# Gate products: gated rows by one compare-and-multiply per token, every second step in two fp32r passes

## The edit

The compare with the second key and the multiplication by the gate, one operation each for four tokens, become one operation per token, with the key and the gate as per-partition scalars. In odd steps the gate is split into an fp32r high part and the rest, the one-hot matrix is written as fp32r (into the free tile `masked`), and each product is two fp32r passes that add up in PSUM. Two operations ahead of the steps split all gates. The rings of four buffers become two of two.

```diff
@@ -325,17 +325,17 @@
                         ("decay_rows", [P, P], F32), ("two_hot_low", [P, 32], F32)]),)),
                 lambda: over([("goH", [P, 8, S], F32R), ("goL", [P, 8, S], F32R), ("gg", [P, 8, S], F32)]))))))
         B.update(over([("rows", [P, 4, D], F32), ("idx", [P, P], U32), ("row_gates", [P, P], F32), ("dots", [P, P], F32),
-                       ("row_weights", [P, P], F32), ("slots", [P, 3, DN], F32), ("i12", [P, 8, 2, 16], U32),
-                       ("cv", [P, 8, 16], F32), ("ci", [P, 8, 16], U32)], (
+                       ("row_weights", [P, P], F32), ("slots", [P, 3, DN], F32)], (lambda: over([("gate_lo", [P, DN], F32)]), lambda: over([
+                       ("i12", [P, 8, 2, 16], U32), ("cv", [P, 8, 16], F32), ("ci", [P, 8, 16], U32)], (
             lambda: over([("qp", [P, 16, S], F32), ("keys", [P, 16, P], F32)], (
                 lambda: over([("gH", [P, 8, S], F32R), ("gL", [P, 8, S], F32R)]),
                 lambda: over([("cc", [P, 2, 8, 16], U32),
                               ("cf", [P, 2, 8, 16], F32), ("eq", [P, 2048], F32),
                               ("eg", [P, 4, P], F32)]))),
-            lambda: over([("onehot", [P, 4, 4, P], F32), ("gated", [P, 4, 4, P], F32),
+            lambda: over([("onehot", [P, 2, 4, P], F32), ("gated", [P, 2, 4, P], F32), ("gated_r", [P, 2, 2, 4, P], F32R),
                           ("stage", [P, 2, P, 32], F32)]),
             lambda: over([("pz", [P, 2, 2, 8, DN], F32R),
-                          ("Ga", [P, 8, DN], F32), ("Gt", [P, TG, 8, 32], F32)]))))
+                          ("Ga", [P, 8, DN], F32), ("Gt", [P, TG, 8, 32], F32)]))))))
         rows_at = [B["rows"][:, n, :] for n in range(4)] + [
             tmp[:, 2 * n:2 * n + 2, :].rearrange("p a b -> p (a b)") for n in range(2)]
         kept = dg
@@ -1027,9 +1027,15 @@
                 r = i % 2
                 E.eng.wait_ge(sems("gb_rows"), i + 1)
                 E.at("gb_copied", i - 1)
+                s = i // 2 % 2
+                onehot_r = masked[:, s, :].rearrange("p (x t) -> p x t", x=4)
                 for x in range(4):
-                    mm = pe.matmul(ps[2 + r][:, x * P:(x + 1) * P], B["gated"][:, i % 4, x], B["onehot"][:, i % 4, x],
-                                   start=True, stop=True)
+                    out = ps[2 + r][:, x * P:(x + 1) * P]
+                    if i % 2:
+                        pe.matmul(out, B["gated_r"][:, s, 0, x], onehot_r[:, x], start=True, stop=False)
+                        mm = pe.matmul(out, B["gated_r"][:, s, 1, x], onehot_r[:, x], start=False, stop=True)
+                    else:
+                        mm = pe.matmul(out, B["gated"][:, s, x], B["onehot"][:, s, x], start=True, stop=True)
                 mm.then_inc(sems("gb_product"), 1)
 
             def beside_gates(at):
@@ -1629,16 +1635,22 @@
                 else:
                     chain(ins)
             E.eng.wait_ge(sems("slots_copied"), 9)
-            equal = ps[4][:, :].rearrange("p (x t) -> p x t", x=4)
+            rounded = B["gated_r"][:, 0, 0].rearrange("p x t -> p (x t)")[:, 0:DN]
+            chain(v.tensor_copy(rounded, B["slots"][:, 2]))
+            chain(v.tensor_tensor(B["gate_lo"][:], B["slots"][:, 2], rounded.bitcast(F32), ALU.subtract))
+            onehot_r = masked[:].rearrange("p s (x t) -> p s x t", x=4)
             for i in range(GATE_STEPS):
-                r = i % 4
-                slot = lambda c: B["slots"][:, c, 4 * i:4 * i + 4].unsqueeze(2).to_broadcast(bc)
+                s = i // 2 % 2
+                first_slots = B["slots"][:, 0, 4 * i:4 * i + 4].unsqueeze(2).to_broadcast(bc)
                 E.at("gb_product", i - 3)
-                E.at("gb_rows", i)
-                chain.after(v.tensor_tensor(equal, iota.unsqueeze(1).to_broadcast(bc), slot(1), ALU.is_equal))
-                v.tensor_tensor(B["onehot"][:, r], iota.unsqueeze(1).to_broadcast(bc), slot(0), ALU.is_equal)
-                chain.wait()
-                v.tensor_tensor(B["gated"][:, r], equal, slot(2), ALU.mult).then_inc(sems("gb_rows"), 1)
+                onehot = onehot_r if i % 2 else B["onehot"]
+                v.tensor_tensor(onehot[:, s], iota.unsqueeze(1).to_broadcast(bc), first_slots, ALU.is_equal)
+                for x in range(4):
+                    t = 4 * i + x
+                    for part in range(2 if i % 2 else 1):
+                        to = B["gated_r"][:, s, part, x] if i % 2 else B["gated"][:, s, x]
+                        ins = v.tensor_scalar(to, iota, B["slots"][:, 1, t:t + 1], (B["gate_lo"][:, t:t + 1] if part else B["slots"][:, 2, t:t + 1]), ALU.is_equal, ALU.mult)
+                ins.then_inc(sems("gb_rows"), 1)
                 if i == DOTS_DONE + 1:
                     E.at("row_acts", 1)
                     chain(v.tensor_tensor(B["row_weights"][:], B["row_weights"][:], B["row_gates"][:], ALU.mult))
```

## What the kernel has to compute

```python
    e1 = jnp.take_along_axis(i1, c // PEER_TOPK, axis=-1)
    e2 = jnp.take_along_axis(i2, c % PEER_TOPK, axis=-1)
    expert = e1 * PEER_N_KEYS + e2
    gate = jax.nn.softmax(vals, axis=-1)
    ...
        u = u_tab[eb]
        act = jax.nn.gelu(jnp.einsum('td,ted->te', hb, u), approximate=False)
        v = v_tab[eb]
        return jnp.einsum('te,ted->td', gb * act, v)
```

## The kernel as it stood

| what | before |
|---|---|
| median of 3 runs | 2930.56 us (2925.71 to 2938.84) |
| profiled execution | 2927.7 us, span 2925.9 us |
| busy in the span | PE 98%, PEld 87%, DVE 69%, POOL 59%, ACT 35% |
| chain that ended last | PE 77%, DVE 14% |
| 2131 to 2220 us (89 us) | PE busy 88.69, DVE 86.60, granted clock 1.00 |
| 2220 to 2300 us (80 us) | PE busy 80.00, DVE 70.54 |
| 2300 to 2371 us (71 us) | PE busy 71.00, DVE 61.21 |
| chain of waits, 2131 to 2372 | the products of L1031 35.6%, the weight tiles' three lines 64%; a step's eight records 0.89 us |

### Profiler output for the unedited kernel

How to read it: one execution, slowest core, us unless ns; L and a number is a source line. 1 busy time by engine, 2 the same in 40 slices (tenths; PEclk the granted TensorE clock), 3 DMA queues, 4 the chain that set the end, 5 groups by cost and what they waited for, 6 DMA issues and landing times.

```text
span 2925.9 us, 40663 instructions
## 1 busy us (share of the span) xinstructions
PE 2860.3 (98%) x15372; PEld 2542.5 (87%) x15372; DVE 2017.6 (69%) x3387; ACT 1038.3 (35%) x1972; POOL 1739.4 (59%) x997
## 2 busy tenths in 40 slices
PE   8999999999999999999999999999999999999999
PEld 6777778888788777778878889999999999999999
DVE  7986369996342534676647589999988956666663
ACT  3153222121122522323341213333366654444443
POOL 4646447776655235521116667888854557787875
PEclk9999999999999999999999999999999999999999
DMA  4223223333332113210003328999977789999995
GB/s 146 88 70 94 72 65 94 96 99 94 94 115 87 37 58 93 80 44 15 23 22 123 108 87 285 338 326 336 328 268 285 296 290 337 343 341 339 349 338 169
DMA packets 196211, 502.87 MB, mean 172 GB/s; under 512 B 15408, under 2 KB 93488, under 8 KB 194480
## 3 DMA queue, kind: packets, MB, share of 16 engines
q1 hardware_dynamic: 73008, 262.64, 27.6%
q0 software_dynamic: 36864, 134.23, 12.2%
q10 hardware_dynamic: 86144, 103.39, 10.5%
HBM read 448.82 MB, written 51.38 MB: 171 GB/s over the span
## 4 chain that ended last, share of the span: by engine, by line
PE 77%; DVE 14%; issue 3%; POOL 2%; ACT 2%; DMA 1%; DVEq 0%; ACTq 0%; POOLq 0%
PE banks L1754 20%; PE banks L1756 20%; PE banks L1755 20%; DVE sb_sq L2476 4%; PE banks L1031 3%; PE banks L892 2%; POOL sb_wL L1739 1%; PE banks L900 1%; DVE sb_tmp L2486 1%; DVE sb_sq L2474 1%; PE banks L1816 1%; PE banks L1790 1%; DVE sb_hL L643 1%; PE banks L1792 1%; PE banks L1791 1%
## 5 line engine op out<-in xcount | busy, mean ns | idle before, releaser
L1721 POOL TENSOR_TENSOR sb_wL<-sb_raw,sb_wH 128x1024 fp32r<-128x1024 f32 x242 | 588.9, 2433 | 854.3 <-PE banks L1756 806.7
L1754 PE MATMUL banks<-sb_hH,sb_wH 128*128 128x512 f32 (+1 forms) x2040 | 759.6, 372 | 11.8 <-DVE sb_hL L643 3.6
L1739 POOL TENSOR_TENSOR sb_wL<-sb_raw,sb_wH 128x1024 fp32r<-128x1024 f32 x253 | 609.2, 2408 | 260.5 <-PE banks L1756 255.7
L1756 PE MATMUL banks<-sb_hH,sb_wL 128*128 128x512 f32 (+1 forms) x2040 | 739.9, 363 | 0.0
L1755 PE MATMUL banks<-sb_hL,sb_wH 128*128 128x512 f32 (+1 forms) x2040 | 739.5, 362 | 0.0
L1754 PEld LDWEIGHTS banks<-sb_hH,sb_wH 128*128 128x128 f32 x2040 | 384.3, 188 | 62.5 <-issue 12.4
L1756 PEld LDWEIGHTS banks<-sb_hH,sb_wL 128*128 128x128 f32 x2040 | 383.5, 188 | 40.7
L1755 PEld LDWEIGHTS banks<-sb_hL,sb_wH 128*128 128x128 f32 x2040 | 384.3, 188 | 38.9 <-issue 1.7
L1196 ACT ACTIVATE sb_wH<-sb_raw 128x1024 fp32r<-128x1024 f32 x253 | 267.8, 1059 | 253.7 <-DMA sb_raw<-in_weights 200.5
L1754 PE MATMUL banks<-sb_pz,sb_wH 128*128 128x384 f32 x1024 | 342.3, 334 | 3.9 <-DVE sb_xT L1678 2.4
L1756 PE MATMUL banks<-sb_pz,sb_wL 128*128 128x384 f32 x1024 | 342.1, 334 | 0.0
(11 more groups left out here) (470 smaller groups left out, 5227.2 us busy)
## 6 DMA issues: line engine op xcount, KB each, us to landing
sb_raw<-in_weights SPq DMA_DIRECT2D x495, 512.0 KB, 3.8
acts<-sb_sq ACTq DMA_DIRECT2D x120, 192.0 KB, 4.9
gates<-sb_stage ACTq DMA_DIRECT2D x12, 1920.0 KB, 8.2
sb_Ga<-acts ACTq DMA_DIRECT2D x30, 768.0 KB, 8.2
sb_Gt<-gates ACTq DMA_DIRECT2D x30, 768.0 KB, 12.1
acts<-sb_xT ACTq DMA_DIRECT2D x1, 2048.0 KB, 7.8
sb_xT<-acts ACTq DMA_DIRECT2D x1, 2048.0 KB, 10.1
out_xT<-sb_xT ACTq DMA_DIRECT2D x8, 256.0 KB, 2.4
```

What stands on the lines that cost most here:

```text
L1721: nc.gpsimd.tensor_tensor(wL[:, t % LOS, :], raw[:, t % RAWS, :], wH[:, t % HIS, :].bitcast(F32), ALU.subtract).then_inc(sems("weights_lo" ...
L1739: nc.gpsimd.tensor_tensor(wL[:, t % LOS, :], raw[:, t % RAWS, :], wH[:, t % HIS, :].bitcast(F32), ALU.subtract).then_inc(sems("weights_lo" ...
L1754: pe.matmul(out, hi, H, start=start, stop=False)
L1756: return pe.matmul(out, lo, H, start=False, stop=stop)
```

## Forecast, written ahead of the run

TensorE paced the gate steps at 2.50 us; VectorE would just take over at 0.60 + 6 x 0.25 + 0.44 = 2.54 us. The stage grows by 4 us, plus 2 ahead of it: 2937 us, range 2918 to 2974.

## Measured

The edit cost 1.5% of the run time.

The changed kernel takes 2972.71 us (median of 3 runs, 2971.63 to 2974.0) against 2930.56: a ratio of 1.0147, 95% interval 1.0130 to 1.0164. It is 42 us slower.

The account below looks back on a forecast made before the run.

Parts of the forecast that it names:

- TensorE gains nothing from fp32r here: Gate steps: odd steps keep eight weight loads, fp32r ones as long as f32 (0.19 us), so 0.89 us of products stays.
- VectorE takes over: Gate steps: VectorE needs 2.54 us a step, 244 us for 96 against 240, so it just sets the pace.
- about 0.26 us of slack a step: Gate steps before the change: VectorE needs about 2.24 us a step beside TensorE's 2.50.
- the price of a small operation: VectorE in the gate steps: 0.25 us each, from 0.12 us fixed and 0.13 us for 128 elements; six a step on average.
- the likeliest sum: VectorE's gate step: 0.60 + 6 x 0.25 + 0.44 = 2.54 us; stage 4 us longer, 2 more ahead; 2937 us.
- The way that the prediction named against itself: Second per-partition scalar costs another 0.06 us: 0.31 us an operation, 2.90 us a step, 38 us more, 2969 us; no separate chance.
- 1.07 us for 1024 elements: VectorE one-scalar operation: of its 1.19 us pitch, 1.07 us are elements, leaving 0.12 us fixed.
- the two new operations ahead of the steps: Ahead of the gate steps: the two new operations add 2 us.
- 2.24 us a step for VectorE: Gate steps before the change: three operations at 0.60 us pitch plus 36 token rows over 96 steps at 1.14 to 1.19 us.

## Review

### Why the prediction was right about the engine and wrong about the size

**The main cause.** The changed kernel is 42 us slower (2972.71 against 2930.56 us) because VectorE took over the pace of the gate steps. With VectorE's eight small operations of the odd steps cut to four, and TensorE's products left as many as they were, the kernel took 2932.06 us; with the second fp32r pass taken off TensorE instead, it still took 2969.53.

**Right: TensorE gains nothing from fp32r here.** The prediction held that eight weight loads set the time of a step's products, whatever the number format. The fp32r products of 128 columns came at a pitch (from start to start) of 0.11 us, the f32 ones too, and the weight loads took 192 ns in both. Where VectorE did not hold them up, with its small operations cut to four, the gate products with both fp32r passes took 240.3 us (2134.0 to 2374.3), against 239.7 in f32. The Trainium skill's "TensorE: Matmul & The Clock Gate", section "LDWEIGHTS (loading the stationary operand)", puts a weight load at the number of its columns divided by 1.2, in ns; for 128 columns that is an estimate of 107 ns, and the pitch here agrees with it. An f32 product already shows two records with a load each, so two fp32r passes, one with the gate's high part and one with the rest, replaced them one for one. That the load, and not the columns, sets this pitch is argued from the equal pitches (f32 products of a single column also came at 0.11 us); no run took the two apart.

**Right: VectorE takes over.** The prediction gave it about 0.26 us of slack a step and let it just become the limit. In the trace it went from 218.4 us busy of 240 to 284.9 of 285, and TensorE's products began to wait for the gated rows.

**Wrong: the price of a small operation.** The prediction counted 0.25 us for a compare-and-multiply of 128 elements, read from an operation with one per-partition scalar, while the new one has two (the key and the gate). It measured 0.32 us, and its record was 401 ns long whether it wrote f32 or fp32r. With the gate's scalar replaced by a constant the pitch was 0.26 us and the kernel took 2938.32 us, so the one-scalar price was nearly right and the second scalar, 0.06 us, was the term left out of the likeliest sum, which came to 2937 us (chances: 0.48 for the same, 0.38 for slower). Six small operations a step make that 0.36 us, and over 96 steps about 35 us. With it VectorE's sum is 0.60 + 6 x 0.32 + 0.43 = 2.95 us a step, 283 us for 96; the gate products took 282.2. The likeliest time was that of a kernel with one scalar. The way that the prediction named against itself, a second scalar as dear as the first, gave 2969 us, 4 us below the measured time. The measured time lies 1.3 us below the upper end of the stated range, 2918 to 2974 us: it is inside because the range had room for this rival, and not by the sum.

**Two readings of rows that were off.** The prediction took 1.07 us for 1024 elements "at the rate of the 512-element rows". Their pitch of 0.60 us would make it 1.20; the 1.07 come out only when the fixed part of an operation is taken off (records of 2048 and 512 elements took 2282 and 680 ns, 1.04 ns an element more). It also put the two new operations ahead of the steps at 2 us; they took 1.0 us in the changed kernel's trace.

**What the parts are worth.** One operation per token in every step, with all products in f32, took 2928.82 us against 2929.06: no difference, since four small operations (0.60 + 4 x 0.32 + 0.43 = 2.31 us) still fit under TensorE's 2.50 us. The split for fp32r turned five operations into nine in every second step, and bought nothing on TensorE.

The exchange of two large operations (1.20 us) for four small ones (1.28 us) also took a wait away. VectorE in the kernel before, from the last operation of one step to the first of the next:

```profile
2137.35 0.68 DVE L1641 TENSOR_TENSOR sb_gated<-banks,sb_slots 128x512 f32<-128x512 f32 x1
2138.14 0.70 DVE L1638 TENSOR_TENSOR banks<-banks,sb_slots 128x512 f32<-128x512 f32 x1
```

The step before had to finish its gated rows first, and the next one began 0.79 us after the last operation's start and not 0.60, unless a token row came between; in the changed kernel, without that wait, the next step began 0.32 us after the last small operation's start (2207.16 to 2207.48), with no gap. The prediction's 2.24 us a step for VectorE leaves it out: 0.19 us in some 60 of 96 steps make 0.12 us a step, an estimate from these rows, so the slack was nearer 0.14 than 0.26 us. The Trainium skill's "VectorE: DVE Perf Modes", section "Rules for kernel authors", advises to keep the count of operations low, rather than that of semaphores. The trace agrees on the count, as four operations cost 0.08 us more than two with twice the elements; but it gives the wait a price too, 0.19 us, more than those 0.08.

### What to carry to other kernels

Before an f32 product of few columns is split into two fp32r passes, count the weight loads: if f32 already shows two records per product and the pitch is that of a load, the split moves no time on TensorE, and making the second operand is an extra on another engine. Price a small VectorE operation by its pitch, with every per-partition scalar that it has, and set the step's sum against the slack of the engine that sets the pace; here 0.06 us in an operation decided between 9 and 42 us. Read that slack off whole steps in the trace, so that the waits between operations are in it.

### What the runs showed of the hardware

A per-partition scalar has a price of its own on VectorE: an operation of 128 f32 elements from PSUM had a record of 341 ns with one and 401 ns with two, and a pitch of 0.26 and 0.32 us. At 1.04 ns an element (records of 512 and 2048 elements from PSUM, 680 and 2282 ns), the 128 elements themselves are only 0.13 us of that. Four small operations with two scalars (1.28 us) thus cost more than the two large ones (1.20 us) that they replaced, for the same gated rows, though they write half as many elements (512 instead of 1024 on each partition).
